# Output projection and middle norm in feature form, row norms applied after the projections, raw x transposed first

**Trace summary.** The page is one execution under the profiler, slowest core; times in us unless marked ns, Lnnn a source line. Parts: engine busy times, 40 slices in busy tenths (PEclk is TensorE's granted clock), DMA queues, the critical chain, the costliest instruction groups (busy, mean ns, idle before and its releaser), DMA issues.

```text
span 3396.9 us, 55232 instructions
## 1 busy us (share of the span) xinstructions
PE 3112.8 (92%) x21106; PEld 2848.2 (84%) x21106; DVE 971.5 (29%) x1663; ACT 1019.0 (30%) x2087; POOL 1118.6 (33%) x900
## 2 busy tenths in 40 slices
PE   6999998877788788898499999999999999999997
PEld 6999776756675555676499999999999999999996
DVE  2033100016433455100622222222222223434444
ACT  3223222312223266323322222222222223333333
POOL 2444333213000022333343444444343433343341
PEclk8999999957698798999699999999999999999998
DMA  4333223131443700124222222222222222222224
GB/s 129 81 83 82 76 75 107 38 93 38 81 116 124 172 1 2 62 72 148 79 82 83 81 83 80 83 80 83 81 83 81 82 77 81 77 83 75 77 86 151
DMA packets 378664, 284.49 MB, mean 84 GB/s; under 512 B 95021, under 2 KB 321357, under 8 KB 374974
## 3 DMA queue, kind: packets, MB, share of 16 engines
q1 hardware_dynamic: 376552, 274.95, 28.7%
q10 hardware_dynamic: 2016, 8.26, 0.7%
HBM read 264.14 MB, written 27.25 MB: 86 GB/s over the span
## 4 chain that ended last, share of the span: by engine, by line
PE 67%; issue 13%; POOL 5%; DVE 5%; ACT 4%; SPq 3%; DMA 0%; POOLq 0%; DVEq 0%; ACTq 0%
PE ps L1934 16%; PE ps L1500 11%; PE ps L1502 11%; PE ps L1501 11%; POOL w_lo L1381 5%; PE ps L1893 2%; PE ps L1894 2%; PE ps L1895 2%; SPq L423 1%; SPq L488 1%; PE ps L1855 1%; PE ps L1821 1%; ACT scores_p L834 1%; PE ps L1774 1%; ACT pT_prompt L845 1%
## 5 line engine op out<-in xcount | busy, mean ns | idle before, releaser
L1453 POOL TENSOR_TENSOR w_lo<-w_raw,w_hi 128x512 fp32r<-128x512 f32 x580 | 747.5, 1289 | 1191.8 <-ACT w_hi L902 673.8
L1500 PE MATMUL ps<-hT_hi,w_hi 128*128 128x288 f32 x3520 | 1044.1, 297 | 8.6 <-POOL w_lo L1453 5.7
L1501 PE MATMUL ps<-hT_lo,w_hi 128*128 128x288 f32 x3520 | 1040.3, 296 | 0.0
L1502 PE MATMUL ps<-hT_hi,w_lo 128*128 128x288 f32 x3520 | 1036.6, 294 | 0.0
L1500 PEld LDWEIGHTS ps<-hT_hi,w_hi 128*128 128x128 f32 x3520 | 661.4, 188 | 8.9 <-POOL w_lo L1453 5.9
L1502 PEld LDWEIGHTS ps<-hT_hi,w_lo 128*128 128x128 f32 x3520 | 664.9, 189 | 0.0
L1501 PEld LDWEIGHTS ps<-hT_lo,w_hi 128*128 128x128 f32 x3520 | 662.7, 188 | 0.0
L902 ACT ACTIVATE w_hi<-w_raw 128x512 fp32r<-128x512 f32 x344 | 218.3, 635 | 825.7 <-PE ps L1502 825.3
L1381 POOL TENSOR_TENSOR w_lo<-w_raw,w_hi 128x512 fp32r<-128x512 f32 x176 | 232.8, 1323 | 408.3 <-ACT w_hi L660 408.3
L660 ACT ACTIVATE w_hi<-w_raw 128x512 fp32r<-128x512 f32 x242 | 152.6, 632 | 631.5 <-PE ps L1502 224.4
L643 DVE TENSOR_TENSOR act_lo<-ffn_act_T,act_hi 128x576 fp32r<-128x576 f32 x172 | 217.8, 1266 | 338.2 <-ACT act_hi L636 338.2
(11 more groups left out here) (345 smaller groups left out, 3641.4 us busy)
## 6 DMA issues: line engine op xcount, KB each, us to landing
w_raw<-in_ffn_w_gate SPq DMA_DIRECT2D x172, 256.0 KB, 2.8
w_raw<-in_ffn_w_up SPq DMA_DIRECT2D x172, 256.0 KB, 2.8
w_raw<-in_ffn_w_down SPq DMA_DIRECT2D x172, 256.0 KB, 2.8
w_raw<-in_w_in SPq DMA_DIRECT2D x144, 256.0 KB, 2.7
w_raw<-in_w_out SPq DMA_DIRECT2D x64, 256.0 KB, 2.7
xin<-in_x_prompt SPq DMA_DIRECT2D x8, 1024.0 KB, 9.8
w_raw<-in_w_in SPq DMA_DIRECT2D x64, 128.0 KB, 2.5
cmp_rows<-in_cache_kv SPq DMA_DIRECT2D x64, 128.0 KB, 3.2
```

The source lines that it names most:

```text
L1453: pool.tensor_tensor(w_lo[:, u % 2, :], w_raw[:, u % 4, :], w_hi[:, u % 2, :].bitcast(F32), ALU.subtract).then_inc(lo_done, 1)
L1500: pe.matmul(o, W[0], X[0], start=(k == 0), stop=False)
L1501: pe.matmul(o, W[0], X[1], start=False, stop=False)
L1502: i = pe.matmul(o, W[1], X[0], start=False, stop=(k == KT - 1))
```

**Old kernel.**

| | us |
|---|---|
| median of 3 runs | 3405.92 (3395.59 to 3409.32) |
| the profiled execution | 3398.64 |
| its span, first to last instruction | 3396.9 |
| busy in it: TensorE matmul | 3112.8 (92%) |
| TensorE weight load, beside it | 2848.2 (84%) |
| GpSimd | 1118.6 (33%) |
| ScalarE | 1019.0 (30%) |
| VectorE | 971.5 (29%) |

**Task.**

```python
def rmsnorm(x, g):
    xf = x.astype(jnp.float32)
    y = xf * lax.rsqrt(jnp.mean(xf * xf, -1, keepdims=True) + EPS)
    return (y * g.astype(jnp.float32)).astype(x.dtype)

def project(x, g_pre, w_in):          # D_MODEL 2048, IN_WIDTH 5696
    p = rmsnorm(x, g_pre) @ w_in
    ...

def block_tail(x, attn, ssm, ffn_hist, w_out, g_mix_post, g_ffn_pre, w_gate, w_up, dw_w, dw_b, w_down, g_ffn_post):
    mix = jnp.concatenate([attn, ssm], -1) @ w_out
    x = x + rmsnorm(mix, g_mix_post)
    h = rmsnorm(x, g_ffn_pre)
    gp = h @ w_gate
    full = jnp.concatenate([ffn_hist.astype(gp.dtype), gp], 1)
    act = jax.nn.gelu(causal_dwconv(full, dw_w, dw_b), approximate=True) * (h @ w_up)
    x = x + rmsnorm(act @ w_down, g_ffn_post)
    return x, full[:, -(FFN_CONV - 1):]
```

**Modification.**

- **Norms as factors.** Gains and row factors are no longer multiplied into the rows. The gain becomes a scalar per partition when the transposed x is emptied from PSUM. The row factor (`rs`) is broadcast over the partitions by five matmuls against the identity (`rs_rows`, `rs_rows2`) and multiplied in where a projection's bank is emptied: by VectorE for feature tiles, as a scale of ScalarE's activation for token units.
- **First stage.** SP loads x by groups of 512 columns. TensorE transposes raw x, five transposes per 128 columns, and forms tile 0's matmuls of the same k right behind (`x_transposes`, `feat_column`). VectorE copies raw x transposed and takes the low part; ScalarE stores it to DRAM (`xTd`) and sums the squares beside tile 1.
- **Output projection in feature form**, 24 matmuls of 288 columns a unit. VectorE empties the banks with the gain, ScalarE squares them, VectorE adds the squares up; sums over the partitions are matmuls with a column of ones (`square_sums`). SP reads x transposed back during column 0.
- **Middle norm in feature form**, 128 features at a time: VectorE multiplies by the row factor, adds x and takes the low part; ScalarE takes the high part and copies x2 back in rows, which SP stores; TensorE transposes x2 for that and forms the first gate tile's matmuls. The sums of x2's squares are made beside the first up tile, and their row factor is applied in the gate and up loop.
- **Gate and up loop** from its second turn; VectorE empties both tiles, gelu moves to the next turn. **Down projection:** 7 units of a column are written out ahead of its loop in place of 3, squares are summed at the columns' ends, and x2 is read back inside the last column. **Last stage:** one VectorE operation per token tile.
- Four joins become counters that the engines raise and do not wait for at once.

The core of the diff:

```diff
@@ ScalarE, first stage
+            for j in range(4):
+                hi(j)
+                for k in range(4 * j, 4 * j + 4):
+                    x_hi(k)
...
+            hi(4)
+            x_square(0)
+            hi(5)
+            x_square(1)
+            x_square(2)
+            hi(6)
+            x_square(3)
+            x_square(4)
+            act.wait_ge(inv_ready, 1)
+            act.activation(rs, rs, ACT.Sqrt).then_inc(rs_ready, 1)
+            hi(7)
+            act.sem_inc(phase, 1)
+            for j in range(4):
+                act.wait_ge(hT_lo_done, 4 * j + 4)
+                act.dma_start(dram(xTd, 512 * j * TOK, [[TOK, 128], [128 * TOK, 4], [1, TOK]]), xTs[:, 4 * j:4 * j + 4, :]).then_inc(xT_stored, 16)
@@ VectorE, first stage
+            for k in range(KT):
+                dve.wait_ge(hT_hi_done, k + 1)
+                dve.tensor_copy(xTs[:, k, :], flat(x_bank(k)))
+                dve.scalar_tensor_tensor(hT_lo[:, k, :], flat(x_bank(k)), gains[:, k:k + 1], hT_hi[:, k, :].bitcast(F32),
+                                         ALU.mult, ALU.subtract).then_inc(hT_lo_done, 1)
@@ TensorE, output projection
-                    for t, (t0, n) in enumerate(TILES):
+                    for f in range(4):
                         if k == 0 and c:
-                            pe.wait_ge(tok_evac, 6 * NTT + NTT * (c - 1) + t + 1)
...
+                            pe.wait_ge(y_evac, 4 * (c - 1) + f + 1)
+                        W = [w[:, u % 2, 128 * f:128 * f + 128] for w in (w_hi, w_lo)]
+                        for x, (wt, mix) in enumerate(((0, hT_hi), (0, hT_lo), (1, hT_hi))):
+                            for h in range(2):
+                                m = pe.matmul(ps[:, 2 * f + h, 0:HALF], W[wt], mix[:, k, HALF * h:HALF * h + HALF],
+                                              start=(k == 0 and x == 0), stop=False, skip_group_check=True)
@@ SP, output projection
+                    if c == 0 and k == 8:
+                        sp.wait_ge(phase, 24)
+                        sp.wait_ge(xT_stored, 64)
+                        for j in range(4):
+                            sp.dma_start(x2T[:, 4 * j:4 * j + 4, :], dram(xTd, 512 * j * TOK, [[TOK, 128], [128 * TOK, 4], [1, TOK]])).then_inc(ld_x, 16)
@@ VectorE, middle norm
+            for k in range(KT + 1):
+                if k < KT:
+                    if k:
+                        dve.wait_ge(x2_ready, k)
+                    ch(dve.tensor_tensor(ps[:, 4:6, 0:HALF], halves(mo[:, k, :]), halves(flat(6)), ALU.mult))
+                    dve.tensor_tensor(halves(x2T[:, k, :]), halves(x2T[:, k, :]), ps[:, 4:6, 0:HALF], ALU.add).then_inc(x2_ready, 1)
+                if k:
+                    dve.wait_ge(hT_hi_done, KT + 2 * NTT + k)
+                    dve.scalar_tensor_tensor(hT_lo[:, k - 1, :], x2T[:, k - 1, :], gains[:, 31 + k:32 + k], hT_hi[:, k - 1, :].bitcast(F32),
+                                             ALU.mult, ALU.subtract).then_inc(hT_lo_done, 1)
@@ TensorE, between output projection and the loop
+            x2_transposes(0)
+            for k in range(KT):
...
+                if k + 1 < KT:
+                    x2_transposes(k + 1)
+                pe.wait_ge(hT_lo_done, KT + 2 * NTT + k + 1)
+                i = feat_column(0, k, (U_FFN + k // 4) % 2)
...
+            feat_tile(2, U_FFN + 4)
+            pe.wait_ge(sq_added, 31)
+            square_sums(0, [xsa[:]])
+            rs_rows2(3)
```

696 lines of the change are left out of this document (393 added, 303 removed).

**Estimate beforehand.** TensorE, always busy in the large stages, was the bound, with three stretches of waits. Gains 11 + 19 + 20 - 0.8 + 6.8 = 56 from 3398.64 us gave 3342.6; half of 7 added made 3346, range 3324 to 3376.

**After the run.** The edit saved 1.7% of the run time.

The changed kernel takes 3346.0 us (median of 4 runs, 3335.8 to 3348.6); the kernel before took 3401.5 beside it (3395.6 to 3409.3). The ratio is 0.9831, with a 95% interval of 0.9807 to 0.9855. The forecast was 3346 in a range of 3324 to 3376. The two profiled executions are 62.9 us apart (spans 3396.9 and 3334.0), the medians 55.5; why the profiled run of the changed kernel is a low one is settled by the first experiment.

The account below looks back on a forecast made before the run.

Parts of the forecast that it names:

- start: Up to the third feature tile: it starts at 59 instead of 70.2 us, 11 gained (0 to 17).
- output projection: Output projection stage: 216 us instead of 235.0, 19 gained (12 to 22), with units of 3.24 us.
- middle and loop: Last output matmul to second gate tile: 20 us gained (10 to 26); gate and up turns unchanged at 25.6.
- tail: Stretch after the down projection: 41.7 us instead of 48.5, 6.8 gained (3 to 9).
- The 38: Start: time in us near which tile 0 of the feature projection ends; upper bound 53.
- the 3 us for ScalarE's stores: Start: ScalarE's four raw x store issues delay tile 2's weight copy by 3 us, bounds 1.5 and 12.
- The rival of a slow TensorE: Interleaved start and middle: TensorE stays at low clock, 25 us less gain, 3371 us; chance 0.14.
- The sum of 78: Last output matmul to second gate tile: 78 us instead of 97.9, including an 8.7 us wait behind the up tile.
- the rival that GpSimd becomes the bound: Weight units: VectorE holds up GpSimd's low parts, costing 143 us, 3489 us in all; chance 0.06.
- the one that the change does less than it says: Raw x traffic makes weights late in two stages; 8 to 12 us gain left, 3395 us; chance 0.05.
- paced by transposes and two bank sets: Tail: the token tiles follow the transposes and two bank sets, tile 4 out at 28.6 us.
- The half of 7 us: Whole kernel: profiled run lay 7 us below its median, so half was added to 3342.6, giving 3346.

Follow-up runs that it names:

- experiment 1: The changed kernel run once more with no edit and a second trace: 3341.7 us, ratio 0.9831 to the kernel before.
- (3): Changed kernel with the output projection back in the old shape, 15 matmuls of 512 columns a unit: that stage took 224.2 us against 213.4.
- experiment 4: Changed kernel with ScalarE squaring output projection tiles only after the whole column: stage 10.0 us longer, second gate tile 13.7 us later.
- experiment 2: Changed kernel without VectorE's copy of raw x at the start, scaled rows stored instead: pace per k still 1.63 us.
- experiment 6: Changed kernel with ScalarE copying the first gate tile out early, sums and broadcasts placed between units of the second gate tile: 3335.6 us, ratio 0.9788.
- 9: Changed kernel with the output projection's tile-by-tile handover carried to the down projection: 3325.1 us, ratio 0.9786.
- experiment 11: Changed kernel with early gate copy, later tail adds and down projection handover, plus the down projection's matmul order in feature, gate and up tiles: 3315.9 us, ratio 0.9745.
- 10: Changed kernel with early gate tile copy, later adds in the tail and down projection handover together: 3312.2 us, ratio 0.9743.
- experiment 5: Changed kernel with unused matmuls filling TensorE's waits behind the first up tile: 1155.0 us from column sums to down projection against 1154.7 and 1155.2.

**Why the forecast was right, point by point.**

| term | put at | measured | by |
|---|---|---|---|
| start | 11 gained | 10.1 (10.6 with the stage behind it) | both traces |
| output projection | 19 | 21.6 | shape 14.5 (3), handover 6.4 (4), 0.7 open |
| middle and loop | 20 | 21.0 | both traces |
| join before the down projection | 0.8 lost | 1.1 | 4.9 against 3.8 |
| down projection | 0 | 0 | |
| tail | 6.8 (3 to 9) | 11.2 | outside its bounds |

The changed stages gained 63 us in the traces where 56 were forecast. That the median fell on 3346 to the microsecond is luck: the medians are only 55.5 us apart, and stages that the change does not touch scatter by more than this difference of 7 us (12 in experiment 1). Of the signs named beforehand, the third feature tile (60.1) and the stretch to the second gate tile (76.1) lie inside, the output projection (213.4) just under its 214 to 219, and the tail (37.3) outside its 40 to 44.

*Start.* The total is right because errors cancel. The 38 is a slip to begin with: 9 + 24 + 3 are 36. x came 2.1 us later than 9, and tile 0 ended at 42.5, 31.4 us behind x's arrival instead of 27. Sixteen k at the pace of 1.63 us are 26.1; 4.5 more went into the transposes and matmuls at half pace before 21.6 and 0.9 into the gap at the last low part. Against that, tile 1's wait for a low part was 1.7 instead of 3, and the 3 us for ScalarE's stores, "the weight copy of tile 2 is queued behind them", never reached TensorE. The forecast had put TensorE and VectorE at 1.5 each; experiment 2 shows that TensorE's own 11 instructions are the pace, its five transposes 0.80 us. The rival of a slow TensorE came true for 10 us and cost those 4.5, not 15: TensorE, never idle, went back to 0.133 us a matmul at 21.6 (at 20.0 in the second trace), as the argument against it said. In the middle the clock read 0.52 from 1584.3 to 1592 and 1.00 from there to 1604, and VectorE kept its 2.19 us a round through both.

*Output projection.* 216 forecast, 213.4 measured. The unit is 3.20, not 3.24; the boundaries are 1.2, not 1.8; the reload of x, put at 1.5, shows as 1.2. The by-the-formula price of the Trainium skill ("TensorE: Matmul & The Clock Gate", Back-to-back issue gap) would make an isolated matmul of 288 columns 122.5 ns, an estimate by that page; the traces have 133 (3.20/24), in single down columns 130. The measurement decides.

*Middle.* The sum of 78 hid two errors of opposite sign: the end of the up tile came 64.1 us behind the last output matmul, not 67.1, and the wait behind it was 3.3 longer than put in. VectorE's triple came every 2.19 us, not 2.3. The wait behind the up tile was 12.0, not 8.7: the last twelve additions (0.98 each, some of them behind GpSimd) ran to 1640.9, and the broadcasts took 2.69, not 1.5, since they ran at low clock. The three meetings with GpSimd cost 1.0 us each, 3 instead of the 2 put in. They bear on the rule of the Trainium skill ("SBUF — State Buffer", Who interferes with whom) that whichever comes first holds the port: here VectorE, which started 0.06 us later, waited, and GpSimd did not (1.84 and 1.28 us). The one low part that started inside a VectorE addition took 1.59 us, so this trace agrees in both orders. In the loop the low parts kept a mean of 1.29 us (430.19/334) and TensorE stood at 100%; so the rival that GpSimd becomes the bound is refuted by the trace, as is the one that the change does less than it says: the reload of x cost 1.2 us, up to 3.1 in other traces, not tens.

*Tail.* This is the mis-sized term. The join was put at 6.7 and took 7.1, the first scaled tile was put at 13.6 and started at 14.8: those steps hold. What failed is "paced by transposes and two bank sets", 3.0 us a tile up to 28.6, with three batches of conv rows of 7.7 behind it: I took the 3.33 us for 16 transposes of the earlier trace rows, a number at low clock, for all five tiles. In the changed tail only the first two are that slow (3.68); from the third on TensorE needs 2.21, VectorE's 2.3 is the pace, tile 4 is out at 26.8, and the conv rows end 5.1 behind it. In experiment 6 the sums and the second tile's transposes came fast as well (1.16 instead of 2.00 us, 1.97 instead of 3.68), and TensorE then simply waited 2.0 us for VectorE: with the clock back, that stretch belongs to VectorE.

*Scatter.* The half of 7 us added to the sum of 3342.6 has no term behind it that a run bears out. The profiled run, 6.8 under the sum, was a low one by the attention and one down column, which no term spoke of: 12 us between two traces of one kernel, as much as the start was worth. Over the thirteen traces of the changed kernel and its variants the output projection began between 1358.7 and 1376.8 us.

**What to carry to other kernels.**

Price a wait on TensorE not by its length alone: read the granted clock of the ten microseconds behind it. Here 1.2 us cost 1.2, some 2 us cost 1.5 more than their length at two boundaries, 3.0 us in four pieces nothing more, and 3.56 us half as much again (experiments 4 and 9). Look at the spacing of equal matmuls too: at the start of the program the clock column read 1.00 while they came at half pace. Handing tiles over one by one before a column ends, or putting the small matmuls of a norm between full units (experiment 6), is worth more than the wait that a profile shows, and when one stage gets such a handover, look for the others that have the same boundary: the down projection had three, untouched, worth 15 us. And look whether a difference stands where the edit can act: 3.4 of the 10.0 us of experiment 4 did not. A duration read behind a wait may be a low-clock duration; don't carry it into a stretch that will be busy.

**What the runs showed of the hardware.**

- In the first stage of both traces of the changed kernel matmuls of 288 columns started 0.24 us apart until 21.6 and 20.0 us and 0.133 apart from then on, without an idle gap between, while the clock column read 1.00.
- At a granted clock of 1.00 the same 24 matmuls took 3.20 us in every unit looked at in the feature, gate and up stages, and 3.12 through single whole columns of the down projection (2.5%, 3.4 us a column), in one trace and not in another of the same kernel. The order of the matmuls does not bring it: with the down projection's order everywhere every unit took 3.20 (experiment 11). Nothing in the rows says what decides it.
- VectorE and GpSimd operations with two operands in SBUF hold each other up by the order of their starts: 1.84 instead of 0.81 us for VectorE's that started 0.06 us later, 1.59 instead of 1.29 for GpSimd's that started 0.32 us into VectorE's.
- Behind the reload of x matmuls kept their 0.133 us after a wait of 1.1 to 1.4 us; after 2.3, 2.4 and 3.1 us (experiments 11, 10 and 4) 12 to 16 of them came 0.24 apart. At the column boundaries of experiment 4 waits of 1.9 and 2.0 us did the same and 3.0 us in four pieces did not.
- The clock was low again behind ten one-column matmuls and a wait of 0.95 us, although 3.7 us of full matmuls stood before them (experiment 5), yet with units of full matmuls around the same small ones it stayed at 1.00 (experiment 6: 1.15 and 1.42 us for sums and broadcasts).
- Four stores of 512 rows each held ScalarE for 2.33 us ahead of its next weight copy; seventeen issues held it 11.88 in the earlier trace rows.
